# Hybrid encoder trunk in float32: squares of the projection tiles on another engine, VectorE's order within a tile, and the separate load stage

## The edit

The load stage is gone. The first layer reads x from the input itself: ScalarE squares each row tile beside rounding it, VectorE adds the squares up beside the splits, and the sums, root and spread of the scale come after the whole first tile and the beta/decay projection. The loop over layers is unrolled in the program, so the first layer can differ from the second. In both layers ScalarE makes both squares of a tile, ahead of the next high weights, and GpSimd only their difference; the high weights of tile t + 2 are made at tile t instead of those of t + 1; and VectorE evacuates a tile first, then applies the taps, then makes the low weights of tile t + 2.

```diff
-def load_input(nc, a, c):
-    ...
+        x_from = a.x_in if first_layer else a.x_res
+        x_squares = [pad[:, 0, 0:SEQ], pad[:, 1, 0:SEQ], out[:, 0, :]]
             # tensor
+                if first_layer:
+                    for k in range(KT):
+                        first_tile(k, halves if k == KT - 1 else (range(NQ),))
+                        if k == 0:
+                            pe.wait_ge(s["ba_split"], 2)
+                        beta_decay(k)
+                    pe.wait_ge(s["ba_copied"], 1)
+                    sum_squares()
+                    spread_scale()
             # gpsimd
-                        pool.wait_ge(s["out_ready"], t + 2)
-                        pool.wait_ge(s["stats_done"], t)
-                        nc.gpsimd.tensor_tensor(high[:], out[:, u, :], out[:, u, :], ALU.mult).then_inc(s["squares_high"], 1)
-                        nc.gpsimd.tensor_tensor(raw, out[:, u, :], out[:, u, :], ALU.mult).then_inc(s["squared"], 1)
-                        pool.wait_ge(s["squares_high"], t + 1)
-                        pool.wait_ge(s["squared"], t + 3)
+                        pool.wait_ge(s["squared"], i * 2 + u + 3)
                         nc.gpsimd.tensor_tensor(low, raw, high[:].bitcast(F32), ALU.subtract).then_inc(s["squares_split"], 1)
             # scalar
+                if first_layer:
+                    for k in range(KT):
+                        square(k)
+                        round_h(k)
+                        if k == 0:
+                            round_ba()
+                    act.wait_ge(s["ba_done"], 1)
+                    nc.scalar.copy(out[0:2 * W_BA, 1, :], ...).then_inc(s["ba_copied"], 1)
+                    root()
+                    copy_scale()
+                def square_tile(t, u):
+                    act.wait_ge(s["out_ready"], t + 2)
+                    act.wait_ge(s["stats_done"], t)
+                    nc.scalar.activation(high[:], out[:, u, :], ACT.Square)
+                    nc.scalar.activation(raw, out[:, u, :], ACT.Square).then_inc(s["squared"], 1)
+                def conv_tile(i, u, squares):
+                    t = i * 2 + u
+                    if squares:
+                        square_tile(t - 1, 1 - u)
+                    split_hi(t + 2, i + 1, u)
+                    act.wait_ge(s["conv_done"], t + 3)
+                    nc.scalar.activation(out[:, u, :], out[:, u, :], ACT.Silu).then_inc(s["out_ready"], 1)
-                        split_hi(t + 1, i + u, 1 - u)
-                        act.wait_ge(s["conv_done"], t + 3)
             # vector
+                if first_layer:
+                    split_h(0)
+                    split_ba()
+                    for k in range(1, KT):
+                        split_h(k)
+                        add_squares(k)
+                    dve.wait_ge(s["x_added"], KT - 1)
+                    inverse_root()
+                keep_taps(1, 0, 1)
+                split_w(1, 1)
                 with dve.Fori(0, CONV_TILES // 2) as i:
                     for u in range(2):
                         t = i * 2 + u
-                        dve.wait_ge(s["conv_done"], t + 2)
-                        keep_taps(t + 1, i + u, 1 - u)
-                        split_w(t + 1, 1 - u)
                         ...
+                        dve.wait_ge(s["conv_done"], t + 3)
+                        keep_taps(t + 2, i + 1, u)
+                        split_w(t + 2, u)
             # build
-        load_input(nc, a, c)
-        with nc.Fori(0, DEPTH) as l:
+        for l in range(DEPTH):
```

More of the change, by code:

```diff
@@ L151, in input_projection @@
     names = ("x_sums x_root x_inv diagonal spread scale_copied norm_loaded small_loaded h_hi h_lo w_loaded0 w_loaded1 w_hi w_lo "
-             "proj_done ba_done psum_free passed " + " ".join(f"x_loaded{k}" for k in range(KT)) + " "
+             "proj_done ba_done ba_copied ba_ready x_squared x_added psum_free passed " + " ".join(f"x_loaded{k}" for k in range(KT)) + " "
              "conv_step taps_kept conv_done out_ready out_stored0 out_stored1 ba_hi ba_split ba_stored edges "
-             "squared squares_high squares_split stats_done rows_copied sums_stored rows_spread root inv_rms rows_stored qk_w_loaded rope_loaded "
+             "squared squares_split stats_done rows_copied sums_stored rows_spread root inv_rms rows_stored qk_w_loaded rope_loaded "
              "ab_loaded0 ab_loaded1 inv_loaded0 inv_loaded1 products added scaled hi lo rope_stored0 rope_stored1")
     with ExitStack() as stack, semaphores(nc, names) as s:
-        b = Buffers(nc, stack, "proj")
+        b = Buffers(nc, stack, f"proj{l}")
         h_hi = b.sbuf("h_hi", [P, KT, SEQ], F32R)
-        with nc.sbuf_tensor("proj_sb_x", [P, KT, SEQ], F32) as x:
+        with nc.sbuf_tensor(f"proj{l}_sb_x", [P, KT, SEQ], F32) as x:
             pass
@@ L162, in input_projection @@
         out = b.sbuf("out", [P, 2, SEQ])
-        with nc.sbuf_tensor("proj_sb_high_squares", [P, SEQ], F32R) as high:
+        with nc.sbuf_tensor(f"proj{l}_sb_high_squares", [P, SEQ], F32R) as high:
             pass
@@ L169, in input_projection @@
         w_rows = w_all[:, :, KT * P:HI_COLS]
-        with nc.sbuf_tensor("proj_sb_w_low", [P, 2, WCOLS], F32R) as w_low:
+        with nc.sbuf_tensor(f"proj{l}_sb_w_low", [P, 2, WCOLS], F32R) as w_low:
             pass
@@ L182, in input_projection @@
         small = c.sq_acc
+        first_layer = l == 0
+        x_from = a.x_in if first_layer else a.x_res
+        x_squares = [pad[:, 0, 0:SEQ], pad[:, 1, 0:SEQ], out[:, 0, :]]
         ps = b.banks()
@@ L201, in _ @@
                 sp.dma_start(w_raw[:, 0, :], a.w_in[l, 0]).then_inc(s["w_loaded0"], 16)
-                sp.dma_start(x[:, 0, :], a.x_res[0]).then_inc(s["x_loaded0"], 16)
+                sp.dma_start(x[:, 0, :], x_from[0]).then_inc(s["x_loaded0"], 16)
                 sp.dma_start(ba_raw[:], a.w_ba[l]).then_inc(s["small_loaded"], 16)
                 for k in range(1, KT):
-                    sp.dma_start(x[:, k, :], a.x_res[k]).then_inc(s[f"x_loaded{k}"], 16)
+                    sp.dma_start(x[:, k, :], x_from[k]).then_inc(s[f"x_loaded{k}"], 16)
                 sp.dma_start(w_raw[:, 1, :], a.w_in[l, 1]).then_inc(s["w_loaded1"], 16)
-                sp.wait_ge(s["out_ready"], 1)
+                sp.wait_ge(s["ba_ready"], 1)
                 sp.dma_start(a.ba, out[0:2 * W_BA, 1, :]).then_inc(s["ba_stored"], 16)
@@ L294, in _, with sum_squares @@
             def _(pe):
[L297 to L300, removed]
+                def sum_squares():
+                    if first_layer:
+                        pe.wait_ge(s["x_added"], KT - 1)
+                    for t in range(NC):
+                        mm = nc.tensor.matmul(ps[:, 4, t:t + 1], c.sq_acc[:, t * P:(t + 1) * P], c.ones[:, 0:1],
+                                              start=True, stop=True)
+                    mm.then_inc(s["x_sums"], 1)
+                if not first_layer:
+                    sum_squares()
                 pe.sem_inc(s["proj_done"], 2)
@@ L329, in _ @@
                 pe.wait_ge(s["w_lo"], 1)
[L330 to L342, removed]
+                halves = (range(0, NQ // 2), range(NQ // 2, NQ))
+                if first_layer:
[5 more added lines that the diff above has]
+                    pe.wait_ge(s["ba_copied"], 1)
+                    sum_squares()
+                    spread_scale()
+                else:
+                    first_tile(0)
+                    first_tile(1)
+                    spread_scale()
+                    first_tile(2)
+                    pe.wait_ge(s["ba_split"], 2)
+                    pe.wait_ge(s["scale_copied"], NQ)
+                    beta_decay(0)
+                    for k in range(3, KT - 1):
+                        beta_decay(k - 2)
+                        first_tile(k)
+                    for k in range(KT - 3, KT):
+                        beta_decay(k)
+                    first_tile(KT - 1, halves)
                 def tile_half(i, u, half, sums=()):
@@ L382, in _ @@
                             tile_half(i, u, half)
-                pe.wait_ge(s["out_ready"], 1)
+                pe.wait_ge(s["ba_ready"], 1)
+                pe.wait_ge(s["scale_copied"], NQ)
                 i = T_Q // 2 + 1
@@ L405, in _ @@
                 pool.sem_inc(s["squared"], T_Q + 2)
-                pool.sem_inc(s["squares_high"], T_Q)
+                if first_layer:
+                    pool.wait_ge(s["ba_copied"], 1)
+                    pool.wait_ge(s["scale_copied"], NQ)
+                    ba = out[0:2 * W_BA, 1, :]
+                    nc.gpsimd.tensor_tensor(ba, ba, scale[0:2 * W_BA, :], ALU.mult).then_inc(s["ba_ready"], 1)
                 pool.sem_inc(s["squares_split"], T_Q)
@@ L424, in round_h, with square, root, round_ba @@
                     nc.scalar.activation(h_hi[:, k, :], x[:, k, :], ACT.Copy, scale=nw[:, k:k + 1]).then_inc(s["h_hi"], 1)
+                def square(k):
```

(117 more changed lines are left out.)

3 lines of the change are left out of this document (1 added, 2 removed).

## The program it belongs to

```python
for l in range(DEPTH):                       # DEPTH = 2
    h = _rmsnorm(x, norm_w[l])
    proj = jnp.einsum('btd,dc->btc', h, w_in[l])
    dn_qkv, dn_z, dn_b, dn_a, at_q, at_k, at_v, at_z = jnp.split(proj, splits, axis=-1)
    # _deltanet_branch: silu(conv(dn_qkv, 5 taps)), then q and k divided by their own norm,
    # beta = sigmoid(dn_b), g = -exp(a_log) * softplus(dn_a + dt_bias), gated delta rule both ways
    # _attention_branch: q, k RMS-normed over 64 dims and rotated, softmax attention
    y = jnp.concatenate([y_dn, y_at], axis=-1)
    x = x + jnp.einsum('btc,cd->btd', y, w_out[l])
return _rmsnorm(x, final_norm_w)
```

## Baseline

| what | value |
|---|---|
| time, median of 3 runs | 4225.28 us (4220.05 to 4226.88) |
| the profiled execution: its time, its span | 4225.21 us, 4223.4 us |
| mean granted TensorE clock | 0.954 |
| busy share TensorE / VectorE / ScalarE / GpSimd | 91% / 69% / 42% / 22% |
| 0 to 30 us: TensorE busy, DMA rate | 0.00 us, 336 GB/s |
| 30 to 60 us: TensorE busy, DMA rate | 9.79 us, 363 GB/s |
| 330 to 340 us: matmuls, granted clock | 45, 1.00 |
| 320 to 330 us: matmuls, granted clock | 37, 0.80 |
| VectorE's addition of one square in the load stage (L141) | 2293 ns |
| ScalarE's square of one 128x2048 tile in the load stage (L133) | 1912 ns |
| ScalarE's rounding of one row tile of x (L424) | 2000 ns |
| GpSimd's three operations for one squared tile (L414, L415, L418) | 3602, 4106, 5349 ns |

### Its profile

One profiled execution on the slowest core, in us unless ns is written; L12 is line 12 of the kernel. 1 busy time (PEld: TensorE's weight loads), 2 busy tenths in 40 slices (PEclk: granted clock), 3 DMA queues, 4 the chain that ended last, 5 costly groups with the idle time before them and its releaser, 6 DMA issues. The chain is left out here.

```text
span 4223.4 us, 56010 instructions
## 1 busy us (share of the span) xinstructions
PE 3841.1 (91%) x19078; PEld 3016.1 (71%) x19078; DVE 2933.6 (69%) x3425; ACT 1789.3 (42%) x2511; POOL 934.0 (22%) x816
## 2 busy tenths in 40 slices
PE   4999997689989999998899999966997999999896
PEld 3877776589957766766778777755996677767674
DVE  4686255566779999985257843836766999999743
ACT  3111011345557777772131101122553777777511
POOL 0054510487500000000002544026953000000000
PEclk9999998889989999999999999987998999999997
DMA  6111154544540000005331112744454300000345
GB/s 254 75 62 60 76 186 158 157 118 137 142 164 23 23 24 25 21 14 177 115 130 61 61 71 96 245 131 109 139 154 129 114 25 21 25 24 21 82 148 224
DMA packets 338080, 424.58 MB, mean 101 GB/s; under 512 B 106128, under 2 KB 255760, under 8 KB 315480
## 3 DMA queue, kind: packets, MB, share of 16 engines
q1 hardware_dynamic: 335032, 401.45, 29.6%
q10 hardware_dynamic: 2880, 20.97, 1.2%
HBM read 274.09 MB, written 148.05 MB: 100 GB/s over the span
## 5 line engine op out<-in xcount | busy, mean ns | idle before, releaser
L1801 DVE TENSOR_REDUCE att_sb_part<-att_banks 128x1 f32<-128x512 f32 x992 | 680.7, 687 | 100.3 <-PE att_banks L1686 86.4
L1788 ACT ACTIVATE att_sb_probs<-att_banks 128x1024 f32<-128x1024 f32 x512 | 525.0, 1025 | 311.0 <-PE att_banks L1714 310.8
L1819 DVE TENSOR_TENSOR att_sb_p_lo<-att_sb_probs,att_sb_p_hi 128x1024 fp32r<-128x1024 f32 x512 | 622.5, 1216 | 18.8 <-ACT att_sb_p_hi L1792 18.8
L1792 ACT ACTIVATE att_sb_p_hi<-att_sb_probs 128x1024 fp32r<-128x1024 f32 x512 | 544.5, 1063 | 16.1
L357 PE MATMUL proj_banks<-proj_sb_h_hi,proj_sb_w_hi 128*128 128x512 f32 x1600 | 506.4, 398 | 31.9 <-DVE proj_sb_pad L507 26.6
L357 PE MATMUL proj_banks<-proj_sb_h_lo,proj_sb_w_hi 128*128 128x512 f32 x1600 | 503.4, 396 | 0.0
L357 PE MATMUL proj_banks<-proj_sb_h_hi,proj_sb_w_low 128*128 128x512 f32 x1600 | 502.6, 396 | 0.0
L414 POOL TENSOR_TENSOR proj_sb_high_squares<-proj_sb_out 128x2048 fp32r<-128x2048 f32 x28 | 100.9, 3603 | 1598.2 <-ACT proj_sb_out L453 1278.8
L1095 PE MATMUL dn_banks<-dn_sb_room 128*128 128x128 f32 x3072 | 381.1, 284 | 61.3 <-DMA dn_sb_room<-proj 27.0
L1095 PEld LDWEIGHTS dn_banks<-dn_sb_room 128*128 128x128 f32 x3072 | 369.2, 199 | 83.5 <-DMA dn_sb_room<-proj 37.3
L1714 PE MATMUL att_banks<-att_sb_q,att_sb_k 68*128 68x512 f32 x1024 | 409.1, 400 | 0.0
(11 more groups left out here) (229 smaller groups left out, 5735.2 us busy)
## 6 DMA issues: line engine op xcount, KB each, us to landing
proj<-proj_sb_out SPq DMA_DIRECT2D x40, 1024.0 KB, 3.8
dn_sb_kq<-proj SPq DMA_DIRECT2D x64, 512.0 KB, 4.9
proj_sb_w_raw<-in_w_in SPq DMA_DIRECT2D x52, 536.0 KB, 3.7
dn_sb_room<-proj SPq DMA_DIRECT2D x32, 768.0 KB, 5.0
proj_sb_x<-x_res SPq DMA_DIRECT2D x16, 1024.0 KB, 12.1
att_sb_q<-att_q SPq DMA_DIRECT2D x64, 256.0 KB, 2.6
ahead_delta<-x_res SPq DMA_DIRECT2D x16, 1024.0 KB, 6.5
x_res<-ahead_delta SPq DMA_DIRECT2D x16, 1024.0 KB, 4.2
```

The costliest lines, as they stand in the source:

```text
L1788: nc.scalar.activation(probs[:, pair % 2], ps[:, 2 * (pair % 2):2 * (pair % 2) + 2, :], ACT.Exp, scale=SCALE).then_inc(s["exp_done"], 1)
L1792: nc.scalar.activation(p_hi[:, pair % SLOTS], probs[:, pair % 2], ACT.Copy).then_inc(s["hi_done"], 1)
L1801: nc.vector.tensor_reduce(part[:, w // NQ, w % NQ:w % NQ + 1], ps[:, 4 + w % 2, :], AX.X, ALU.max) \
L1819: nc.vector.tensor_tensor(p_lo[:, pair % SLOTS], probs[:, pair % 2], p_hi[:, pair % SLOTS].bitcast(F32), ALU.subtract).then_inc(s["lo_done ...
```

## Measured

Run time went down by 1.6%.

The kernel after takes 4156.11 us (median of 4 runs, 4152.82 to 4159.07) against 4226.08 us before: the ratio is 0.9835, with a 95% interval of 0.9822 to 0.9848. That is 70.0 us or 1.65% less. The profiled execution took 4156.78 us, with a span of 4155.0 us.

What follows compares the result with a forecast made beforehand. The prediction took TensorE to bound the input projection, apart from the start and the convolution. It summed 4225 - 30 (start) - 50 (convolution) = 4145 us, with nothing for the unrolled loop; range 4118 to 4183 us.

Steps and rivals of the forecast that it cites:

- 30 us at the start: Start of the first layer: x moved once before use, tile 1 starting near 71 us, about 30 us gained.
- 50 us in the convolution: Convolution: removing nearly all of TensorE's waits and slow-clock stretches, 23 to 27 us a layer, gains 50 us over two layers.
- high weights made two tiles ahead and less work on GpSimd: Convolution: high weights two tiles ahead and 8 us less GpSimd work per tile should remove nearly all the loss.
- four such waits make 13.3 us in a layer: Convolution: TensorE stands 3.71 us after VectorE's wait and low weights; four such waits make 13.3 us in a layer.
- first tile at 15 us: Start: with x moved once before it is used, the first tile comes at about 15 us.
- the last addition of a square done at 50 us: Start: VectorE's splits and additions for seven row tiles, some 35 us with the first split, last to 50 us.
- the sums of squares 7.0 us: Start: TensorE's sums of squares, hidden before and now exposed, take 7.0 us.
- root to the copy of the scale 7 us: Start: root, diagonals and spread of the scale, now exposed, take 7 us.
- The last products and the copy: Start: the last products and the copy of the small projection, now exposed, take 4 us.
- low weights and evacuation (3 us): Start, ahead of tile 1: low weights and evacuation, now exposed, take 3 us.
- Of the unrolled layer loop I expect nothing either way: Loop over layers: unrolling it in the program neither gains nor loses time.
- The way to the other side: Squared convolution tiles: squares ahead of high weights hold up TensorE, 99 us over 16 tiles, giving 4294 us; slower 0.03.

## Looking back

### Why the prediction was right in direction and range, and 11 us too low

The forecast was 4145 us, from 30 us at the start and 50 us in the convolution; the kernel measured 4156.11 us, 70.0 us less than before. Both mechanisms were there, and both sizes were too large: by the traces the start gave 26.3 us and the tiles behind it 44.8 us, and 2.7 us were lost in later stages for a reason that stays open.

The main cause of the gain is the convolution stage, 44.8 us over two layers by the traces (22.3 and 22.5 us). Before, VectorE, and not TensorE, set the pace of the tiles whose squares were taken. The tiles alternate, so two of them are one cycle. VectorE took 54.4 us from the copy of the taps at 310.64 us to the second next at 365.04 us. In this cycle it waited 2.69 us for TensorE; the other 51.7 us, with 6.7 us of waiting for ScalarE's weights in them, were its own need.

```profile
310.64 0.18 DVE L496 COPY proj_sb_taps<-proj_sb_w_raw 128x16 f32<-128x16 f32 x1
313.44 4.18 DVE L500 TENSOR_TENSOR proj_sb_w_low<-proj_sb_w_raw,proj_sb_w_hi 128x1024 fp32r<-128x1024 f32 x1 [2.62 <-ACT proj_sb_w_hi L446]
336.05 0.17 DVE L496 COPY proj_sb_taps<-proj_sb_w_raw 128x16 f32<-128x16 f32 x1
340.29 1.22 DVE L500 TENSOR_TENSOR proj_sb_w_low<-proj_sb_w_raw,proj_sb_w_hi 128x1024 fp32r<-128x1024 f32 x1 [4.06 <-ACT proj_sb_w_hi L446]
345.34 1.23 DVE L507 TENSOR_TENSOR proj_sb_pad<-proj_banks,proj_sb_scale 128x1024 f32<-128x1024 f32 x1 [2.69 <-PE proj_banks L357]
365.04 0.17 DVE L496 COPY proj_sb_taps<-proj_sb_w_raw 128x16 f32<-128x16 f32 x1
```

In the kernel after, with TensorE never idle, the same two tiles take 47.9 us:

```profile
301.43 0.17 DVE L524 COPY proj_sb_taps<-proj_sb_w_raw 128x16 f32<-128x16 f32 x1
349.36 0.17 DVE L524 COPY proj_sb_taps<-proj_sb_w_raw 128x16 f32<-128x16 f32 x1
```

The excess of VectorE, 3.8 us in two tiles, came out as one wait of TensorE of 3.7 us in every second tile, and each was followed by a stretch at 1.2 GHz. After, VectorE waits 4.9 and 5.1 us for TensorE in the two tiles, and TensorE runs through at a granted clock of 1.00.

The prediction said that high weights made two tiles ahead and less work on GpSimd would do this together. The runs show that either is enough to remove these waits. With only the squares moved to ScalarE the kernel took 4185.4 us, 40.6 us less than before, although VectorE went on waiting for ScalarE's weights; it had 2.6 and 2.1 us to spare in two such tiles, and the tiles of a layer took about 3 us more than in the kernel after. With the new order (high weights two tiles ahead, evacuations first) and the squares left on GpSimd the kernel took 4154.0 us, no slower than with both; VectorE had 1.7 and 1.8 us to spare. With both parts it has 4.9 and 5.1 us, but spare time on an engine that is no longer the limit buys nothing. Adding 6.8 us of VectorE work to each convolution tile of the kernel after brought six waits a layer back and cost 22.9 us.

The step that failed in this term is its count: "four such waits make 13.3 us in a layer". One of the four, 2.2 us, stands at the start of tile 1 and not in the convolution; no slower matmuls followed it in the kernel before, and it stayed in layer 1 (2.2 us there in both kernels). Three waits of 3.7 us are 11.1 us. The rest of the 22.4 us of a layer lies in the small waits for plain tiles (3.0 us in layer 0, 2.1 us in layer 1) and in three stretches at the lower clock. The one behind the wait that ends at 318.8 us cost 2.5 us: twelve matmuls took 5.3 us, and 2.8 us is their time at the rate of the matmuls behind them. Not every stretch was priced in this way. In layer 0 the new, longer pause ahead of tile 1 also left the first ten or so matmuls of that tile at the lower clock, which was allowed for at the start.

The start was forecast step by step, and most steps held: first tile at 15 us (14.57 measured), the last addition of a square done at 50 us (49.69), the sums of squares 7.0 us (6.2), root to the copy of the scale 7 us (7.4). The last products and the copy ended 5.9 us after the additions, where 4 us were given. The step that failed is "low weights and evacuation (3 us)": from the last copy of the scale at 69.34 us to TensorE's start at 76.35 us it took 7.0 us. ScalarE's rounding of the high weights of tile 1 (1.07 us) had been left out, and the low weights took 4.72 us, because GpSimd's product for the small projection ran beside them. With that product held back they took 1.23 us and tile 1 began at 73.06 instead of 76.35 us. Without the load stage, but with the old convolution, the kernel took 4203.6 us: 22.4 us less than before, where 30 had been forecast.

"Of the unrolled layer loop I expect nothing either way" held: unrolled alone, 4221.9 us against 4226.0, ratio 0.9996 (0.9986 to 1.0006).

The way to the other side, that the two squares hold up TensorE by delaying the high weights and give 4294 us, did not happen. The high weights are ready a full tile ahead. In one case the squares began at 306.48 us, when the sums of the tile before were done, and the high weights of the tile after next were ready at 313.7 us; VectorE took them up at 325.5 us and TensorE needed them later still.

### What to carry to other kernels

Compare the cycle of each engine, over as many tiles as it takes to repeat, before pricing its waits: here an excess of 3.8 us over the 47.9 us of two tiles cost a layer 22 us, in part through the slow clock behind each wait, and either of two cuts larger than it brought 19 to 22 us a layer back. Two remedies that each exceed the same excess do not add up, so price them together and try the simpler one first. Where a stage is merged into the next, lay out the chain that used to be hidden as far as the first matmul behind it, with every small cast in it and with what runs beside it at that moment.

### What the runs showed of the hardware

In these traces VectorE and GpSimd held each other up one operation at a time, and did not share their time. The low weights, a VectorE operation with two inputs in SBUF, took 1.22 us alone and 4.72 us when they began 0.85 us behind GpSimd's 4.49 us product: they ended 1.08 us after it, about their own length. In the run with the order changed and the squares on GpSimd, the first tap (one tensor input in SBUF, 1.29 us alone) took 4.65 us beside a GpSimd square of 3.60 us. Evacuations, with one input in PSUM, took 1.22 us with or without GpSimd. It holds the other way too: GpSimd's difference took 5.71 us where it began 0.05 us behind a tap of 1.29 us, and 4.62 us where it came first, as beside the copy of the taps in the run with more VectorE work. The Trainium skill, SBUF — State Buffer, section "Who interferes with whom", says that a VectorE instruction with two SBUF inputs contends with a GpSimd instruction that reads SBUF, that `copy` and `tensor_scalar` can too where their operands allow it, and that the one that comes second is fully blocked. The traces agree: the low weights, the first tap and the copy of the taps (3.70 us instead of 0.17) each came second and ended 0.02 to 1.1 us after GpSimd's operation.

The waits of TensorE were not alike for its clock. Behind the wait of 3.71 us in the kernel before, the granted clock was 0.50, which is 1.2 GHz, for about 6 us (by windows):

```profile
315.00:318.00 3.00, 0.11 (x1) 0.00 (x0) 3.00 (x2) 0.00 (x0) 3.00 (x2) 0.88 0.79 283
318.00:321.00 3.00, 2.19 (x5) 1.82 (x6) 2.96 (x3) 0.00 (x0) 3.00 (x1) 0.50 0.08 31
321.00:324.00 3.00, 3.00 (x8) 2.35 (x8) 2.96 (x2) 0.00 (x0) 2.92 (x2) 0.50 0.00 0
```

After waits of 0.8 and 1.2 us, in the run with more VectorE work, it stayed at 1.00. Between these the same wait had both outcomes. In all eight kernels TensorE waits 2.18 us ahead of tile 1 of layer 1. In seven of them the first two matmuls behind the wait took 0.70 us together; in the kernel with the new start alone they took 1.19 us, and the granted clock was 0.60 from 2143 to 2146 us. The kernel after, and then that one:

```profile
2122.75 0.70 PE L341 MATMUL proj_banks<-proj_sb_h_hi,proj_sb_w_hi 128*128 128x512 f32 x2 [2.18 <-DVE proj_sb_pad L535]
...
2143.65 1.19 PE L341 MATMUL proj_banks<-proj_sb_h_hi,proj_sb_w_hi 128*128 128x512 f32 x2 [2.18 <-DVE proj_sb_pad L524]
```

The granted clock also fell where TensorE was busy by the profile: while it made the sums of squares of layer 0 in the kernel after (55.79 to 61.87 us, behind a wait of 1.9 us), it went to 0.50, and the spreads of the scale behind them took 5.41 us, where they took 3.60 us before. The view is not to be trusted everywhere: in the kernel before it gives 1.00 from 54 to 63 us, yet four matmuls of 512 columns took 2.04 us at 57.16 us and 1.08 us at 61.91 us.

```profile
56.00:59.00 3.00, 3.00 (x19) 3.00 (x18) 0.00 (x0) 0.91 (x1) 0.00 (x0) 0.59 0.00 0
59.00:62.00 3.00, 2.87 (x14) 2.78 (x14) 0.00 (x0) 0.10 (x1) 0.00 (x0) 0.50 0.00 0
```
